# Six pieces of work put in another order in a kernel of four transformer layers on one core

**Trace summary.** How to read it: one execution, slowest core, us unless ns; L and a number is a source line. 1 busy time by engine, 2 the same in 40 slices (tenths; PEclk the granted TensorE clock), 3 DMA queues, 4 the chain that set the end, 5 groups by cost and what they waited for, 6 DMA issues and landing times.

```text
span 1233.2 us, 19137 instructions
## 1 busy us (share of the span) xinstructions
PE 1165.0 (94%) x7413; PEld 1044.4 (85%) x7413; DVE 828.6 (67%) x1340; ACT 662.8 (54%) x1096; POOL 163.1 (13%) x192
## 2 busy tenths in 40 slices
PE   2899999999989999999999889999999998999998
PEld 2887899998789899998789578888888986888887
DVE  6888998766577454566559757666664665666664
ACT  2447733465466554675455664455564666544452
POOL 0200000055015000243105000000000452000000
PEclk9999999999989999999999999999999999999999
DMA  9996679902557556433443336556545333565552
GB/s 324 298 290 226 218 266 293 344 7 81 161 187 239 173 179 198 137 104 103 154 137 113 129 115 198 193 179 203 179 163 171 103 115 122 174 205 183 192 179 95
DMA packets 154266, 219.82 MB, mean 178 GB/s; under 512 B 5884, under 2 KB 114848, under 8 KB 154176
## 3 DMA queue, kind: packets, MB, share of 16 engines
q1 hardware_dynamic: 153072, 216.43, 54.1%
q0 software_dynamic: 1104, 2.16, 0.5%
HBM read 217.53 MB, written 1.05 MB: 177 GB/s over the span
## 4 chain that ended last, share of the span: by engine, by line
PE 72%; DVE 13%; DMA 8%; ACT 5%; issue 2%; POOL 1%; SPq 0%; DVEq 0%; ACTq 0%; POOLq 0%
PE ps L737 12%; PE ps L741 6%; PE ps L725 6%; PE ps L729 5%; PE ps L726 5%; PE ps L803 5%; PE ps L804 5%; PE ps L808 5%; DMA raw_weights<-in_a_w_in 5%; DVE w_lo L1799 4%; DVE acc L1883 3%; PE ps L774 2%; PE ps L776 2%; PE ps L782 2%; ACT w_hi L1395 2%
## 5 line engine op out<-in xcount | busy, mean ns | idle before, releaser
L1799 DVE TENSOR_TENSOR w_lo<-raw_weights,w_hi 128x1024 fp32r<-128x1024 f32 x348 | 430.9, 1248 | 218.6 <-ACT w_hi L1395 216.9
L1395 ACT ACTIVATE w_hi<-raw_weights 128x1024 fp32r<-128x1024 f32 x348 | 363.5, 1055 | 266.3 <-DMA raw_weights<-in_a_w_in 94.4
L725 PE MATMUL ps<-act_both,w_hi 128*128 128x256 f32 x960 | 241.5, 289 | 5.3 <-ACT w_hi L1395 5.1
L726 PE MATMUL ps<-act_both,w_hi 128*128 128x256 f32 x960 | 237.7, 285 | 0.0
L725 PEld LDWEIGHTS ps<-act_both,w_hi 128*128 128x128 f32 x960 | 185.6, 193 | 11.0 <-issue 9.5
L726 PEld LDWEIGHTS ps<-act_both,w_hi 128*128 128x128 f32 x960 | 185.7, 193 | 1.4 <-issue 1.0
L737 PE MATMUL ps<-act_both,w_hi 128*128 128x512 f32 x672 | 167.8, 392 | 0.0
L737 PEld LDWEIGHTS ps<-act_both,w_hi 128*128 128x128 f32 x672 | 121.9, 189 | 22.5
L729 PE MATMUL ps<-act_both,w_lo 128*128 128x256 f32 x960 | 135.1, 284 | 0.0
L729 PEld LDWEIGHTS ps<-act_both,w_lo 128*128 128x128 f32 x960 | 124.3, 192 | 0.2 <-DVE w_lo L1799 0.2
L803 PE MATMUL ps<-w_hi,act_both 128*128 128x512 f32 x296 | 116.9, 395 | 0.6 <-DVE act_both L2192 0.3
(11 more groups left out here) (283 smaller groups left out, 1634.1 us busy)
## 6 DMA issues: line engine op xcount, KB each, us to landing
raw_weights<-in_ffn_w SPq DMA_DIRECT2D x66, 1024.0 KB, 5.2
raw_weights<-in_a_w_in SPq DMA_DIRECT2D x32, 1024.0 KB, 5.9
raw_weights<-in_mod_w SPq DMA_DIRECT2D x24, 1024.0 KB, 5.4
raw_weights<-in_kv_w SPq DMA_DIRECT2D x16, 1024.0 KB, 5.7
raw_weights<-in_b_w_in SPq DMA_DIRECT2D x16, 1024.0 KB, 5.7
raw_weights<-in_od_w_qkv SPq DMA_DIRECT2D x12, 1024.0 KB, 5.1
raw_weights<-in_kv_mod_w SPq DMA_DIRECT2D x8, 1024.0 KB, 5.7
raw_weights<-in_a_w_out SPq DMA_DIRECT2D x8, 1024.0 KB, 5.0
```

The lines of the kernel that those rows point to most:

```text
L725: pe.matmul(dst, wh[:, k, :], act_hi[:, base + k, :], start=(k == 0), stop=False)
L726: pe.matmul(dst, wh[:, k, :], act_lo[:, base + k, :], start=False, stop=False)
L1395: act.activation(half_view(w_hi, s), HALVES[s][2], ACT.Copy).then_inc(hi_done, 1)
L1799: dve.tensor_tensor(half_view(w_lo, s), HALVES[s][2], half_view(w_hi, s).bitcast(F32), ALU.subtract).then_inc(lo_done, 1)
```

**Timings so far.**

- time, median of 3 runs: 1234.24 us (1233.48 to 1235.05)
- time of the profiled execution: 1235.02 us
- its span in the profile: 1233.2 us
- TensorE (PE) busy: 1165.0 us, 94%
- VectorE (DVE) busy: 828.6 us, 67%
- ScalarE (ACT) busy: 662.8 us, 54%
- GpSimd (POOL) busy: 163.1 us, 13%
- moved by DMA: 219.82 MB, mean 178 GB/s
- chain that ended last: PE 72%, DVE 13%, DMA 8%, ACT 5%, issue 2%, POOL 1%

**Reference program.**

```python
def first_block(x, c, ...):
    for l in range(2):
        shift, scale, gate = split(silu(c) @ mod_w[l] + mod_b[l], 3)
        h = rms(x, norm_g[l]) * (1 + scale) + shift
        if l == 0:
            y = hgrn2(h, ...)      # per chunk: where(causal, q_dec k_in^T, 0) v + q_dec state
                                   # state = dl * state + k_st^T v
        else:
            k, v, F = shared_kv(x, c, ...)          # k = rms(h @ kv_w[:, :2048]), v = h @ kv_w[:, 2048:4096]
            y = fox(h, ..., k, v, F)                # softmax(q k^T / sqrt(d) + F_t - F_s, causal) v
        x = x + gate * y

def second_block(x, ...):
    for layer in range(2):
        h = rms_norm(x, norm_mix_g[layer])
        x = x + (even_mixer(h, ...)     # rms_norm of q and k; top-64 attention; multiscale_pool; @ w_out
                 if layer == 0 else
                 odd_mixer(h, ...))     # stick-breaking attention; @ w_out
        h = rms_norm(x, norm_ffn_g[layer])
        x = x + (silu(h @ w1) * (h @ w3)) @ w2
```

**Change tried.**

1. Recurrence: VectorE saves the states of head i - 1 before it copies the masked scores of head i; before, it did so after.
2. The four pieces of modulation weights that make the second gate are loaded and summed after pieces 8, 10, 12 and 14 of the `kv` list (the values); before, after pieces 1 to 4 (the keys).
3. Stick-breaking attention: the last half of `od_out` is split one step earlier in ScalarE's and VectorE's programs.
4. Sparse attention: the second query norm is taken within the second `choose`, the norms of it and of the keys no longer make splits first, and the pooled features are split by GpSimd and no longer by VectorE.
5. Forgetting attention: for the last five heads VectorE makes the low parts behind the probabilities, no longer ahead of them.
6. Start: a small identity of 8 x 8 is loaded for the turning of `c`, the vectors are issued by ScalarE after `silu`, `x` is issued one piece earlier, and `norm(0)` on TensorE comes ahead of `mod_columns(2)`.

The functions of the kernel that the diff calls are printed above. The diff, cut to the changed lines and what stands next to them:

```diff
     for n in range(16):
         pieces.append(("kv", n))
-        if 1 <= n <= 4:
+        if n in (8, 10, 12, 14):
             pieces.append(("mod", *mods.pop(0)))
...
         c_turned, rows_turned, cols_ready = sem("c_turned"), sem("rows_turned"), sem("cols_ready")
         silu_c_ready = sem("silu_c_ready")
+        eps_written = sem("eps_written")
         unit_ready = sem("unit_ready")
...
         vec_rows = [work[:, 0:P], work[:, P:2 * P]]
         c_row = work[0:KD, 2 * P:3 * P]
+        c_ident = work[0:KD, 3 * P:3 * P + KD]
         ROWS_A = sum(n for _, n in VEC_A)
...
                 link(pool.tensor_scalar(mixed[:, g, PAD:], src[:, 2 * PAD:], 1.0 / step, None, ALU.mult))
                 pool.tensor_tensor(mixed[:, g, :], mixed[:, g, :], u[:, PAD:], ALU.subtract).then_inc(st("ev_mixed"), 1)
+            for pair in range(2):
+                wait_read(pool, "ev_pool", pair)
+                c = slice(OUT2 + 4 + 2 * pair, OUT2 + 6 + 2 * pair)
+                full = pooled[:, 2 * pair:2 * pair + 2, :]
+                pool.tensor_copy(act_hi[:, c, :], full).then_inc(st("ev_pool_hi"), 1)
+                pool.wait_ge(st("ev_pool_hi"), pair + 1)
+                pool.tensor_tensor(act_lo[:, c, :], full, act_hi[:, c, :].bitcast(F32), ALU.subtract)\
+                    .then_inc(st("ev_pooled"), 1)
             for c in range(HE // 2):
...
 
 
-            pe.wait_ge(c_in, 16)
+            pe.wait_ge(c_in, 32)
+            pe.transpose(ps[:, 5, 0:KD], c_row, c_ident).then_inc(c_turned, 1)
             pe.wait_ge(ident_in, 16)
-            pe.transpose(ps[:, 5, 0:KD], c_row, ident[0:KD, 0:KD]).then_inc(c_turned, 1)
             pe.wait_ge(rows_a_in, 16 * len(VEC_A))
...
             mod_columns(0)
             mod_columns(1)
+            norm(0)
             mod_columns(2)
-            norm(0)
             mod_columns(3)
...
                 if n >= 1:
                     head_square_sums(ones_r, n - 1)
-                for m in mod_end.get(("kv", n), ()):
-                    mod_columns(m)
             for n in range(4):
                 project_tokens("v", "kv", KV, (lambda: head_square_sums(ones_r, 7)) if n == 0 else None)
+                for piece in (8 + 2 * n, 9 + 2 * n):
+                    for m in mod_end.get(("kv", piece), ()):
+                        mod_columns(m)
             bank = open_unit("forget")
...
         def _(sp):
             sp.dma_start(c_row, a["c"].rearrange("a (r c) -> (a r) c", c=P)).then_inc(c_in, 16)
+            sp.dma_start(c_ident, const[0:KD, 0:KD]).then_inc(c_in, 16)
             for n in range(len(PIECES)):
...
                 sp.dma_start(dst, src).then_inc(loaded[n % NRAW], 16)
                 if n == 2:
-                    vector_rows(sp, VEC_A, vec_rows[0], rows_a_in)
-                if n == 3:
                     sp.dma_start(x[:, :, :], a["x"][0].rearrange("(t p) n -> p t n", p=P)).then_inc(x_in, 16)
...
             act.wait_ge(c_turned, 1)
             act.activation(silu_c, ps[:, 5, 0:KD], ACT.Silu).then_inc(silu_c_ready, 1)
+            vector_rows(act, VEC_A, vec_rows[0], rows_a_in)
+            act.wait_ge(eps_written, 1)
             norm(0, SELF, scale0, shift0)
...
                 if p % 2 == 1 and p < 6:
                     take_queries(1 + p // 2)
-                advance(last_v + NSPLIT + 2 * p - 1)
+                advance(last_v + NSPLIT + 2 * p - (p < HO // 2))
                 if p >= 1:
...
                 dve.wait_ge(mod_read, m + 1)
 
-            dve.memset(eps_t, EPS)
+            dve.memset(eps_t, EPS).then_inc(eps_written, 1)
             dve.wait_ge(silu_c_ready, 1)
...
             dve.wait_ge(cols_ready, 1)
             for m in range(1, 4):
-                if m == 3:
+                mod_sum(m, 0)
+                if m == 2:
                     rstd_diagonal(0, 0)
                     rstd_diagonal(0, 1)
-                mod_sum(m, 0)
                 mod_sum(m, 1)
...
                 if i >= HA + 2:
                     advance(last_ag + NSPLIT + i - HA - 2)
-                if i < HA:
-                    dve.wait_ge(st("att_ready"), i + 1)
-                    if i >= 2:
-                        dve.wait_ge(st("o_ready"), i - 1)
-                    dve.copy_predicated(att_sb[:, i % 2, :, :], att_mask[:, :, :],
-                                        ps[:, 4 + i % 2, 0:T].rearrange("p (t c) -> p t c", t=2))\
-                        .then_inc(st("att_masked"), 1)
                 if 1 <= i < HA + 1:
...
                             link(ins)
                     ins.then_inc(st("state_saved"), 1)
+                if i < HA:
+                    dve.wait_ge(st("att_ready"), i + 1)
+                    if i >= 2:
+                        dve.wait_ge(st("o_ready"), i - 1)
+                    dve.copy_predicated(att_sb[:, i % 2, :, :], att_mask[:, :, :],
+                                        ps[:, 4 + i % 2, 0:T].rearrange("p (t c) -> p t c", t=2))\
+                        .then_inc(st("att_masked"), 1)
             advance(first_half[AT[("kv", 0)]] - 1)
...
             norm(1, KV, scale_kv, shift_kv)
 
-            def normed(stage, i, n, dst, gain):
-
-                bank = unit_of(stage, i)
+            def normed(stage, i, n, dst, gain, ahead=True):
+
+                bank = unit_of(stage, i) if ahead else unit_bank(FIRST[stage] + i)
 
...
                     dve.tensor_scalar(row_neg[:, c:c + 2], row_max[:, c:c + 2], -1.0, None, ALU.mult)\
                         .then_inc(st("fx_max"), 1)
-                if i < HA + 5:
+                if i < HA:
                     advance(last_g + NSPLIT - 1 + i)
...
                                                 None, ALU.mult)
                     ins.then_inc(st("fx_prob"), 1)
+                if HA <= i < HA + 5:
+                    advance(last_g + NSPLIT - 1 + i)
             advance(first_half[AT[("ev_qi", 0)]] - 1)
...
             link(dve.tensor_tensor(score, score, causal, ALU.add))
 
-            def choose(q, n, splits):
+            def choose(q, n, splits, meanwhile=None):
 
...
                 if TOPK // 8 in splits:
                     advance(splits[TOPK // 8])
+                if meanwhile is not None:
+                    meanwhile()
                 dve.tensor_scalar(sel_eq[:, 0:n], score[:, q], least, None, ALU.is_equal)
...
                 link(dve.tensor_scalar(sel_gt[:, 0:n], sel_gt[:, 0:n], -FAR, FAR, ALU.mult, ALU.add))
                 link(dve.tensor_tensor(ev_bias_t[:, q], sel_gt[:, 0:n], causal[:, q], ALU.add))
-
-            def split_pooled(pair):
-                wait_read(dve, "ev_pool", pair)
-                c = slice(OUT2 + 4 + 2 * pair, OUT2 + 6 + 2 * pair)
-                full = pooled[:, 2 * pair:2 * pair + 2, :]
-                dve.tensor_copy(act_hi[:, c, :], full).then_inc(st("ev_pool_hi"), 1)
-                dve.wait_ge(st("ev_pool_hi"), pair + 1)
-                dve.tensor_tensor(act_lo[:, c, :], full, act_hi[:, c, :].bitcast(F32), ALU.subtract)\
-                    .then_inc(st("ev_pooled"), 1)
 
...
             choose(Q1, T, {0: last_i + 4, 2: last_i + 5, 4: last_i + 6, 6: last_i + 7, 8: last_i + 8})
             normed("ev_q0", 0, 16, evq[:, 0:2, :], ev_q_gain)
-            choose(Q0, P, {1: last_i + 10, 4: last_i + 11})
-            normed("ev_q1", 0, 17, evq[:, 2:4, :], ev_q_gain)
-            normed("ev_k", 0, 18, evk, ev_gain[:, 1:2])
+            choose(Q0, P, {1: last_i + 10, 4: last_i + 11},
+                   lambda: normed("ev_q1", 0, 17, evq[:, 2:4, :], ev_q_gain, False))
+            normed("ev_k", 0, 18, evk, ev_gain[:, 1:2], False)
             first_out = first_half[AT[("ev_out", 0)]]
-            split_pooled(0)
+            advance(first_out + 1)
             ds_maxima(0)
-            split_pooled(1)
             advance(first_out + 2)
...
                     dve.tensor_copy(o_full[0:HD2, c % 2, :], sb_bank(2 * c)[0:HD2, 0:T])
                     dve.tensor_copy(o_full[HD2:P, c % 2, :], sb_bank(2 * c + 1)[HD2:P, 0:T]).then_inc(st("sb_out"), 1)
+                if p == HO // 2:
+                    advance(last_v + NSPLIT + 2 * p)
                 if p < HO // 2:
                     advance(last_v + NSPLIT + 2 * p - 1)
                     for h in (2 * p, 2 * p + 1):
```

**Forecast.** TensorE, busy for 94% of the span, was taken as the bound, with only its idle 68 us to win. Terms 3.5 - 0.5 + 2 + 2 + 2 + 0.5 + 1 = 10.5 us, partly discounted, gave 1225 us, between 1217 and 1231.

**Outcome.** Change in run time: -1.3%.

The changed kernel takes 1218.96 us (median of 4 runs, 1216.49 to 1219.64) against 1234.11 us for the kernel before beside it: a ratio of 0.9873, 95% interval 0.9856 to 0.9890, or 15.2 us. The profiled spans are 1233.2 and 1217.8 us, 15.4 us apart. Of these 15.4 us, 8.6 are idle time of TensorE (68.2 us before, 59.6 after) and 6.8 are its busy time (1165.0 and 1158.2 us).

A forecast was written before the change was run, and what follows sets the result against it.

The forecast's parts named there:

- The premise: Whole kernel: TensorE is busy for 94% of the span, so only its idle 68 us can be won.
- Gate pieces: Keys' stage: TensorE's 4.6 us wait for GpSimd's low squares mostly goes, some 3.5 us, less 0.5 us for new values waits.
- States ahead of the masked copy: Recurrence: L955 waits only 0.9 us, of which 0.5 us was counted as gain.
- Sparse attention: Logits wait 1.8 us, pooling product 1.7 us; earlier norm and removed splits save perhaps 2 us, GpSimd's split takes some back.
- Late probabilities: Turning of the probabilities at L1059 waits 3.1 us in four places; some 2 us go with the low part moved.
- last low part: L830 waits 2.3 us for the last low part; 2 us go.
- Start: First 22 us are already bound by DMA; the earlier `c` buys little, a better-filled queue gives about 1 us.
- The discount: Whole kernel: part of the 10.5 us sum will be replaced by the next wait in line, hence 1225 us.

**Why the prediction was right, and where it was not.**

The forecast was 1225 us, 9.2 us faster, with a range of 1217 to 1231; the kernel took 1218.96 us. The direction, the range and the main place were right. Two terms of the sum were far too small, one had the wrong sign, and a discount was not needed. That the total still fell into the range is in part luck: a loss of 2.6 us at the sparse attention, where 2 us of gain were forecast, hid part of what the other terms were short, and 1.0 to 2.3 us of the gain are slow spells of TensorE that come and go with the same code.

**The premise.** The forecast said that only TensorE's 68 us of idle time can be won. That failed: of the 15.4 us between the traces, 8.6 are idle time and 6.8 are busy time (1165.0 us before, 1158.2 after). Products at a lower clock are booked as busy, and so was most of what the recurrence lost.

**The main cause.** The largest part of the gain comes from the keys' stage of the shared projections. Before, four pieces of modulation weights were loaded and summed among the eight key pieces, and they held the slots that the key pieces needed; the chain went from a sum on VectorE into the load of a key piece. The keys with the values and gates behind them took 165.20 us before and 156.77 after, 8.43 of the 15.4 us. With this one part made alone they took 157.75 us; with this one part undone they took 163.45 us again. So the part is worth 7.45 us where it was made alone, and 5.7 us where it was undone and compared with a run on the same chip that had it (157.73 us); 1.0 of the 8.43 us is a slow spell at the head of the stage, which does not belong to it.

**Gate pieces: right in mechanism, 3.0 us forecast, 8.4 measured.** The step took the 4.6 us in which TensorE waited for GpSimd's low parts of the keys' squares (the low squares), gave 3.5 us of it, and took off 0.5 us for new waits among the values. What it left out is the clock. Before, the granted clock of the keys' stage was 0.91 on average, after it was 1.00. Of the 10.2 us by which the stage became shorter, 4.3 are idle time (60.07 - 55.45 against 49.88 - 49.59), 1.8 are the gate's own adding products, which came back among the values as the +1.76 us there, and the remaining 4.1 us are products that ran slower: full speed is 2.4 GHz, and a part of the stage was granted 1.2 GHz (between 367.06 and 370.06 us the granted clock was 0.50). The values got no new wait: TensorE was busy in all 106.89 us of that stretch.

The slow products lie in two spells. The first is in the first 6 us of the stage, at a clock of 0.72, behind a wait of 1.9 us for ScalarE that all seven traces have. Five of the seven have the spell, two of them with the gate pieces moved; the changed kernel's trace is one of the two without. With the pieces moved the keys took 50.86 and 50.84 us with the spell, 49.88 and 49.87 without. The second follows TensorE's longest wait for the low squares, 3.4 us. Before, and with the pieces put back among the keys:

```profile
361.06:373.06 12.00, 8.59 (x51) 8.20 (x50) 8.22 (x8) 8.37 (x12) 6.13 (x6) 0.72 0.70 242
```

```profile
353.62:365.62 12.00, 9.69 (x65) 9.25 (x64) 9.34 (x9) 8.38 (x12) 7.00 (x6) 0.86 0.74 242
```

None of the four traces with the pieces moved has this one. The Trainium skill, "TensorE: Matmul & The Clock Gate", Part 1, says that the lower clock is what the engine falls to when it idles and that activity releases it. The second spell agrees with that; the first, which comes and goes behind the same wait of 1.9 us, shows that idle time here does not settle it alone. Nor does each wait for the low squares bring a spell: with only a quarter of the gate's sums made and all its loads kept among the keys, TensorE waited 3.3 us, 2.2 at the longest, and the clock stayed at 1.00 behind the head.

The sums and the transfers share the cause. With three quarters of the sums left out but all loads kept the keys were 3.65 us shorter, while TensorE still waited 3.3 us; taking loads and sums away gave the rest.

**States ahead of the masked copy: 0.5 us forecast, 3.3 measured.** The step read only TensorE's listed wait, 0.9 us at the outputs, as the price. That list counts idle time between matmuls whose ends are modelled, and so missed most of what each head lost: of the 3.3 us only 0.7 were idle time (45.45 - 44.51 against 42.12 - 41.88), the other 2.6 were booked as busy. The loads of the weights show more. First the outputs' weight loads before the change (idle time 2.0 us), then after it (0.1 us):

```profile
L955 PEld LDWEIGHTS ps<-work,act_f 128*128 128x128 f32 x52 | 7.8, 190 | 2.0 <-issue 0.5
```

```profile
L965 PEld LDWEIGHTS ps<-work,act_f 128*128 128x128 f32 x52 | 7.9, 192 | 0.1
```

The timeline of one head tells why. Before, VectorE's masked copy (L2013) waits 0.78 us, the last two states (L2023) stand behind it and end at 265.84 us, and the outputs (L955) begin 0.11 us later:

```profile
264.46 0.45 DVE L2013 COPY_PREDICATED work<-att_mask,ps 128x256 f32<-128x256 int32 x1 [0.78 <-PE ps L959]
265.11 0.73 DVE L2023 SCALAR_TENSOR_TENSOR work<-work,small,ps 128x128 f32<-128x128 f32 x2
265.95 0.46 PE L955 MATMUL ps<-work,act_f 128*128 128x128 f32 x2
```

By the program the masked copy of head i waits for the outputs of head i - 2, the states of head i - 1 only for those of head i - 3, so the old order made the states wait for what they do not need. After, they (L2028) end at 266.25 us and the outputs that need them (L965) begin 1.07 us later, so the states are no longer the last thing that the outputs wait for:

```profile
265.52 0.73 DVE L2028 SCALAR_TENSOR_TENSOR work<-work,small,ps 128x128 f32<-128x128 f32 x2
267.32 0.39 PE L965 MATMUL ps<-work,act_f 128*128 128x128 f32 x2
```

In those stretches of the two timelines the turnings of successive heads begin 2.90 us apart before (264.48 and 267.38) and 2.69 after (263.29 and 265.98). From the fourth turning to the last, twelve steps, it is 35.1 us before (249.66 to 284.75) and 32.4 after (249.77 to 282.13), 2.7 of the 3.3 us. With the masked copy put back in front and all else changed, the recurrence took 45.78 us instead of 42.12. The stretch hardly varies: 45.4 to 45.8 us in the four traces with the old order, 42.1 in the three with the new one.

**Sparse attention: 2 us gained forecast, 2.6 us lost measured.** This step failed in its sign. The earlier query norm and the removed splits gained 1.3 of the 2 us: with the split of the pooled features given back to VectorE, and these kept, the stretch took 74.64 us against 75.96 before. The pooling product's wait (1.7 us) went, but the logits still waited 1.5 us of 1.8 for their norm. And the step named GpSimd's slower split but took nothing off the sum for it. On GpSimd a pair took 3.8 us, on VectorE 1.15 us; the first output product waited 3.1 us for it, and the granted clock of the stretch was 0.96 instead of 1.00. Giving it to GpSimd cost 3.9 us. The Trainium skill, "GPSIMD Engine Reference", 4.1 Engine selection, says of elementwise work with two inputs that GpSimd is about twice as slow as VectorE; here the subtraction took 2.13 us against 0.69, three times as long, and for this kernel the measurement decides.

**Late probabilities: 2 us forecast, 2.65 measured; last low part: 2 us forecast, 2.4 measured.** Both steps were right: the turning of the probabilities waited 0.9 us instead of 3.1, and the wait for the last low part vanished. No run undid either part alone, but their stretches repeat: the forgetting attention took 108.0 to 108.1 us in the three traces with the old order and 105.4 in the four with the new one, the stretch up to the last products of the stick-breaking attention 311.3 against 308.9. Behind the latter the products and the norm took 1.3 us less at a clock of 1.00 instead of 0.79. Whether these 1.3 us are the order's stays open: with the old order this stretch took 8.27, 8.26 and 6.70 us, the last without a slow spell, and with the new one 7.0 in all four traces.

**Start: 1 us forecast, 0.75 measured at the first product**, and 0.86 us lost in the next stretch, which the change does not touch. The first product began at 38.3 to 38.7 us in the four traces with the new start and at 39.3 to 40.0 in the three with the old one. But the stretch behind it varied between 201.0 and 206.7 us over the traces, so whether the start is worth anything at the end stays open.

**The discount.** The sum of 10.5 us was cut to 9.2 because the next wait in line would take some back. A new wait that cost more than the change saved came only at the sparse attention.

**What to carry to other kernels.**

Where an engine that bounds the kernel waits, ask what clock it is granted behind the wait: removing the wait can give more than its length, here up to 4.3 us of idle time and some 3 us of slow products behind it. Then look whether a slow spell belongs to the change at all: one at the head of the same stage, worth 1.0 us, came and went with the same code. Ahead of a step that is fed through a few slots, put the loads that nobody needs yet where the engine that consumes them has slack, and look for a short step of an in-order program that stands between two engines' turns, even if the list of waits prices it at less than a microsecond. Before elementwise work goes to the idler engine, compare its latency on that engine with the slack of the one who waits: idle time of GpSimd was there, slack at the first output product was not.

**What the runs showed of the hardware that was not expected.**

The stretch ahead of the recurrence, where the DMA engines were busy for 84% of the time, took 205.8 us in the trace of the kernel before and 201.1 us, with the same code up to there, in the kernel that moved only the gate pieces. Between 46 and 91 us the loads came at 290 GB/s in the first and 309 in the second, and TensorE idled 2.9 us in the first only. The changed kernel's trace had 289 GB/s, and the five traces of the experiments, on two chips, 307 to 313. Whether the chip or the hour makes this difference is not shown:

```profile
46.00:91.00 45.00, 42.07 (x337) 40.37 (x336) 36.44 (x47) 19.26 (x25) 0.00 (x0) 1.00 0.90 290
```

```profile
46.00:91.00 45.00, 45.00 (x368) 44.04 (x367) 39.37 (x50) 22.25 (x29) 0.00 (x0) 1.00 0.94 309
```

GpSimd's conversion of a 128x512 tile took 1.59 us while VectorE subtracted two SBUF tiles (the low parts, from 667.81 us on) and 0.61 us for the second pair, at 671.64 us, while VectorE worked on a tile of only 128x4. The Trainium skill, "GPSIMD Engine Reference", 1. Specifications, says that GpSimd shares its SBUF interfaces with VectorE and contends with VectorE instructions that have two SBUF inputs; the two durations agree with that, though no run here took VectorE's work away to show it.
